# First pieces as plain transfers with casts on ScalarE and VectorE, and x and the weights laid out in pieces

### What is the reference?

```python
mod = jax.nn.silu(c) @ ada_w[l] + ada_b[l]            # ada_w: 1024 x 6144
sh1, sc1, g1, sh2, sc2, g2 = jnp.split(mod, 6, axis=-1)
h = modulate(rmsnorm(x, norm1_g[l]), sh1, sc1)        # h * (1 + scale) + shift
proj = h @ w_in[l]                                    # w_in: 1024 x 2560
xr, gr, q, k, v = jnp.split(proj, splits, axis=-1)
y_rnn = rg_lru_group(xr, gr, ...)                     # conv, gates, scan, * gelu(gr)
y_att = chunk_attention_group(q, k, v, rel_bias[l])
y = jnp.concatenate([y_rnn, y_att], axis=-1) @ w_out[l]
x = x + g1[:, None, :] * y
h = modulate(rmsnorm(x, norm2_g[l]), sh2, sc2)
up = causal_dwconv(h @ w_up[l], ffn_conv_w[l], ffn_conv_b[l])
ug, uv = jnp.split(up, 2, axis=-1)
x = x + g2[:, None, :] * ((jax.nn.silu(ug) * uv) @ w_down[l])
return rmsnorm(x, final_g)
```

### What does the change do?

x and all weights are stored in DRAM so that what one transfer takes is contiguous for each partition. The first four ada_w pieces and the first w_in piece go as f32 on SP's queue into five staging buffers, each in two halves; ScalarE casts the first half of each (blocks 0 to 3) and VectorE the second into wring. x tiles 2 and 3 use memory of staging buffers 3 and 4, and so wait for their casts. The order of transfers is x0, ada 0, ada 1, x1, ada 2, ada 3, w_in 0, x2, x3, small parameters. Statistics, normalisation and h of x tiles 2 and 3 stand at other places in the streams of the three engines.

```diff
-    xT = din("xT", [D, S])
+    x_p = din("x_p", [4, 128, 8, 512])
-    ada_w = din("ada_w", [D, 6 * D])
+    ada_p = din("ada_p", [12, 128, 8, 512])
-    w_in = din("w_in", [D, 2560])
+    win_p = din("win_p", [5, 128, 8, 512])
-    w_out = din("w_out", [D, D])
-    w_up = din("w_up", [D, 2 * DFF])
+    wout_p = din("wout_p", [2, 128, 8, 512])
+    wup_p = din("wup_p", [2 * NFC, 128, 8, 128])
-    w_down = din("w_down", [DFF, D])
+    wdn_p = din("wdn_p", [8, 128, NFC, 128])
...
+    stage = [alloc("stage%d" % i, [128, 8, 512], F32, at=a) for i, a in enumerate((XRP, HY, HY + 16384, QS + 16384, VT))]
...
+        def load_stage(i):
+            src = ada_p[i] if i < 4 else win_p[0]
+            for k in range(2):
+                h.dma_start(out=stage[i][:, 4 * k:4 * k + 4, :], in_=src[:, 4 * k:4 * k + 4, :]).then_inc(sem["f%d" % (2 * i + k)], 16)
         load_xn(0)
+        load_stage(0)
+        load_stage(1)
         load_xn(1)
+        for i in range(2, 5):
+            load_stage(i)
+        for t in (2, 3):
+            e.wait_ge("cast_a", t + 2)
+            e.wait_ge("cast_d", t + 2)
+            load_xn(t)
         for dst, src in ((p_cw, cw), ...
-        e.wait_ge("w3", 16)
-        load_xn(2)
-        load_xn(3)
...
-        for i in range(4):
-            weights(i, ada_v, i)
-        weights(4, win_v, 0)
         e.wait_ge("x7", 16)
         e.wait_ge("mod_mm", 4)
         for i in range(4):
-            weights(i, win_v, i + 1)
+            weights(i, win_p, i + 1)
...
         stats1(0)
         mod_piece(0)
+        mod_piece(1)
         stats1(1)
-        for i in range(1, 4):
-            mod_piece(i)
+        mod_piece(2)
+        mod_piece(3)
         for i in range(VA0):
             ip_part(i, 0, 8)
-            if i == 1:
+            if i == 4:
                 stats1(2)
-            elif i == 4:
+            elif i == 7:
                 stats1(3)
...
+        def cast(i):
+            e.wait_ge("f%d" % (2 * i), 16)
+            h.activation(wring[i][:, 0:4, :], stage[i][:, 0:4, :], AF.Copy).then_inc(sem["cast_a"], 1)
...
         squares1(0)
         norm1(0)
+        cast(0)
+        cast(1)
         squares1(1)
         norm1(1)
+        cast(2)
+        cast(3)
+        cast(4)
+        h1(0, 0, 4)
+        h1(1, 0, 4)
+        squares1(2)
+        norm1(2)
+        squares1(3)
+        h1(2, 0, 4)
+        norm1(3)
+        h1(2, 4, 8)
+        h1(3, 0, 8)
...
+        def cast(i):
+            e.wait_ge("f%d" % (2 * i + 1), 16)
+            h.tensor_copy(wring[i][:, 4:8, :], stage[i][:, 4:8, :]).then_inc(sem["cast_d"], 1)
...
         h1(0)
+        cast(4)
         h1(1)
...
         for i in range(VA0):
+            ip_tile(i)
+            if i == 2:
                 squares1(2)
+            elif i == 5:
                 squares1(3)
+                norm1(2, 0, 4)
+            elif i == 6:
+                norm1(2, 4, 8)
             elif i == 7:
-                norm1(3)
-            ip_tile(i)
+                norm1(3, 0, 4)
+            elif i == 8:
+                norm1(3, 4, 8)
```

More of the change, by code:

```diff
@@ L116 @@
 SEMS = (["c_in", "prm0", "prm", "init", "wab", "wxb", "idn", "tn"] + ["x%d" % i for i in range(8)] + ["w%d" % i for i in range(5)]
-        + ["pre_act", "pre_dve", "n1_sqa", "n1_sqd", "n1_mm", "n1_ln", "n1_rstd", "n1_xn", "n1_ha", "n1_hd"]
+        + ["pre_act", "pre_dve", "n1_sqa", "n1_sqd", "n1_mm", "n1_ln", "n1_rstd", "n1_xn", "n1_ha", "n1_hd", "cast_a", "cast_d"] + ["f%d" % i for i in range(10)]
         + ["mod_mm", "mod_dve", "gm1", "gm2", "etab"]
@@ L164, in build_program @@
     ident = din("ident", [128, 128])
-    w_out = din("w_out", [D, D])
-    w_up = din("w_up", [D, 2 * DFF])
+    wout_p = din("wout_p", [2, 128, 8, 512])
+    wup_p = din("wup_p", [2 * NFC, 128, 8, 128])
     fcw = din("fcw", [128, 44 * 3])
     fcb = din("fcb", [128, 44])
-    w_down = din("w_down", [DFF, D])
+    wdn_p = din("wdn_p", [8, 128, NFC, 128])
     outT = nc.dram_tensor("outT", [D, S], F32, kind="ExternalOutput").ap()
     x2d = nc.dram_tensor("x2d", [D, S], F32, kind="Internal").ap()
[L173 to L177, removed]
     x2_v = x2d.rearrange("(kc p) n -> p kc n", p=128)
-    wdn_v = w_down.rearrange("(kc p) n -> p kc n", p=128)
     off = [B0]
@@ L338, in load_xn @@
             for k in range(2):
-                h.dma_start(out=xn[t][:, 4 * k:4 * k + 4, :], in_=x_v[:, 4 * k:4 * k + 4, cols(t)]).then_inc(sem["x%d" % (2 * t + k)], 16)
+                h.dma_start(out=xn[t][:, 4 * k:4 * k + 4, :], in_=x_p[t, :, 4 * k:4 * k + 4, :]).then_inc(sem["x%d" % (2 * t + k)], 16)
+        def load_stage(i):
+            src = ada_p[i] if i < 4 else win_p[0]
+            for k in range(2):
+                h.dma_start(out=stage[i][:, 4 * k:4 * k + 4, :], in_=src[:, 4 * k:4 * k + 4, :]).then_inc(sem["f%d" % (2 * i + k)], 16)
         load_xn(0)
+        load_stage(0)
+        load_stage(1)
         load_xn(1)
+        for i in range(2, 5):
[4 more added lines that the diff above has]
+            load_xn(t)
         for dst, src in ((p_cw, cw), (p_cb, cb), (p_ba, rba), (p_bx, rbx), (p_lam, rlam),
@@ L355, in load_x @@
             for k in (0, 4):
-                h.dma_start(out=xb[t][k // 4][:], in_=x_v[:, k:k + 4, cols(t)]).then_inc(sem["xr%d" % t], 16)
+                h.dma_start(out=xb[t][k // 4][:], in_=x_p[t, :, k:k + 4, :]).then_inc(sem["xr%d" % t], 16)
         def store_x2(t):
@@ L404, in weights @@
         def weights(slot, src, i):
-            h.dma_start(out=wring[slot][:], in_=src[:, :, i * 512:(i + 1) * 512]).then_inc(sem["w%d" % slot], 16)
-        for i in range(4):
-            weights(i, ada_v, i)
-        weights(4, win_v, 0)
+            h.dma_start(out=wring[slot][:], in_=src[i]).then_inc(sem["w%d" % slot], 16)
         e.wait_ge("x7", 16)
@@ L424, in late_ada @@
                 e.wait_ge("mod_mm", i - 1)
-            weights(4 if i % 2 == 0 else 0, ada_v, i)
+            weights(4 if i % 2 == 0 else 0, ada_p, i)
         def rg_product(u):
@@ L447, in pool_program @@
         e.wait_ge("ip_mm", 48)
-        weights(1, wout_v, 0)
+        weights(1, wout_p, 0)
         rg_product(2)
@@ L455, in pool_program @@
         e.wait_ge("ip_mm", 64)
-        weights(2, wout_v, 1)
+        weights(2, wout_p, 1)
         rg_product(6)
@@ L460, in load_u @@
         def load_u(n):
-            c0 = n % 2 * DFF + n // 2 * 128
             if n >= NU:
                 e.wait_ge("up_mm", up_count(n - NU, 1))
-            h.dma_start(out=uring[n % NU][:], in_=wup_v[:, :, c0:c0 + 128]).then_inc(sem["u%d" % (n % NU)], 16)
+            h.dma_start(out=uring[n % NU][:], in_=wup_p[n % 2 * NFC + n // 2]).then_inc(sem["u%d" % (n % NU)], 16)
         def load_d(m):
-            h.dma_start(out=wd[m][:], in_=wdn_v[:, :, m * 128:(m + 1) * 128]).then_inc(sem["wd%d" % m], 16)
+            h.dma_start(out=wd[m][:], in_=wdn_p[m]).then_inc(sem["wd%d" % m], 16)
         def gate_product(f, k):
@@ L545, in mod_piece @@
             slot = i if i < 4 else 4 if i % 2 == 0 else 0
-            e.wait_ge("w%d" % slot, 16 if i < 4 else 16 * (i // 2) if slot == 4 else 16 * (i // 2 + 1))
+            if i < 4:
+                e.wait_ge("cast_a", i + 1)
+                e.wait_ge("cast_d", i + 1)
+            else:
+                e.wait_ge("w%d" % slot, 16 * (i // 2 - 1) if slot == 4 else 16 * (i // 2))
             e.wait_ge("pre_dve", 2)
@@ L552, in mod_piece @@
             mm.then_inc(sem["mod_mm"], 1)
-        WIN_AT = ((4, 16), (0, 32), (1, 32), (2, 32), (3, 32))
+        WIN_AT = ((4, 0), (0, 16), (1, 16), (2, 16), (3, 16))
         def ip_part(i, ka, kb):
@@ L568, in ip_part @@
             for kc in range(ka, kb):
+                if p == 0:
+                    e.wait_ge("cast_a" if kc < 4 else "cast_d", 5)
                 if t >= 2 or kc < 4:
@@ L656, in out_part @@
                 slot = 1 + m // 4
-                e.wait_ge("w%d" % slot, 48)
+                e.wait_ge("w%d" % slot, 32)
                 e.wait_ge("rg_y", 8)
@@ L803, in norm1, with h1 @@
             h.activation(rstd1[t % 2][:], rstd1[t % 2][:], AF.Exp, scale=-0.5).then_inc(sem["n1_rstd"], 1)
-        def h1(t):
+        def cast(i):
+            e.wait_ge("f%d" % (2 * i), 16)
+            h.activation(wring[i][:, 0:4, :], stage[i][:, 0:4, :], AF.Copy).then_inc(sem["cast_a"], 1)
+        def h1(t, k0, k1):
             e.wait_ge("gm1", 1)
-            for kc in range(4 if t < 2 else 8):
+            for kc in range(k0, k1):
                 e.wait_ge("n1_xn", 8 * t + kc + 1)
@@ L841, in gate_tanh @@
             j = u % 4
+            if u == 0:
+                e.wait_ge("pre_dve", 6)
             if u == 1:
@@ L871, in act_program @@
         h.activation(p_cl, p_cl, AF.Ln, bias=1.0).then_inc(sem["pre_act"], 1)
[L872 to L877, removed]
-        norm1(3)
-        h1(3)
-        e.wait_ge("pre_dve", 6)
         e.wait_ge("pad", 4)
@@ L1008, in dve_program @@
         h.memset(ones_bf[:], 1.0).then_inc(sem["init"], 1)
```

(60 more changed lines are left out.)

### Where does the old version spend its time?

The page is one execution under the profiler, slowest core; times in us unless marked ns, Lnnn a source line. Parts: engine busy times, 40 slices in busy tenths (PEclk is TensorE's granted clock), DMA queues, the critical chain, the costliest instruction groups (busy, mean ns, idle before and its releaser), DMA issues.

```text
span 856.4 us, 12266 instructions; the slowest of 8 cores (848.4 to 856.4 us)
## 1 busy us (share of the span) xinstructions
PE 771.4 (90%) x4189; PEld 368.0 (43%) x4262; DVE 530.2 (62%) x635; ACT 412.1 (48%) x502; POOL 305.2 (36%) x236
## 2 busy tenths in 40 slices
PE   0338999997999999978999999999999999999996
PEld 0113445443444444433444444444444444444585
DVE  1637698675554487967877777777777732116444
ACT  1336459889576777548545454545445420001021
POOL 2002003322205444521453545445453447544400
PEclk9999999999999999989999999999999999999999
DMA  9999909996543101569633344443333179403523
GB/s 182 193 249 168 151 13 130 127 139 147 51 127 120 50 2 47 201 133 262 79 38 37 38 39 42 42 39 38 38 38 38 12 65 188 49 0 99 197 100 99
DMA packets 113340, 81.46 MB, mean 95 GB/s; under 512 B 71808, under 2 KB 93696, under 8 KB 113152
## 3 DMA queue, kind: packets, MB, share of 16 engines
q0 software_dynamic: 88608, 37.52, 38.5%
q1 hardware_dynamic: 24672, 43.15, 15.8%
HBM read 101.40 MB, written 16.78 MB: 138 GB/s over the span
## 4 chain that ended last, share of the span: by engine, by line
PE 70%; DMA 7%; ACT 7%; issue 6%; DVE 5%; POOL 2%; another core or an unknown queue 2%; DVEq 0%; ACTq 0%; POOLq 0%
PE psum L739 32%; PE psum L759 16%; PE psum L574 11%; DMA wring<-ada_w 7%; ACT pbuf L924 3%; PE psum L664 3%; PE psum L577 2%; PE psum L650 2%; PE psum L629 2%; PE psum L632 1%; DVE xn L1028 1%; POOL gbuf L477 1%; ACT h L940 1%; POOL wd L467 1%
## 5 line engine op out<-in xcount | busy, mean ns | idle before, releaser
L739 PE MATMUL psum<-h,uring 128*128 128x512 bf16 x1380 | 303.2, 379 | 4.0 <-ACT h L940 1.6
L739 PEld LDWEIGHTS psum<-h,uring 128*128 128x128 bf16 x1408 | 137.4, 98 | 169.6 <-issue 4.7
L759 PE MATMUL psum<-gbuf,wd 128*128 128x512 bf16 (+1 forms) x870 | 154.1, 336 | 2.6 <-POOL gbuf L477 1.6
L574 PE MATMUL psum<-hy,wring 128*128 128x512 bf16 x499 | 114.5, 387 | 10.7 <-DMA wring<-w_in 8.7
L759 PEld LDWEIGHTS psum<-gbuf,wd 128*128 128x128 bf16 x880 | 86.0, 98 | 69.0 <-issue 2.9
L477 POOL TENSOR_TENSOR gbuf<-cg,cv 128x1024 bf16<-128x1024 f32 x44 | 104.0, 2364 | 20.8 <-DVE cv L1200 20.3
L973 ACT ACTIVATE cg<-psum,prm 128x1024 f32<-128x1024 f32 x44 | 52.9, 1203 | 92.0 <-PE psum L739 87.6
L924 ACT ACTIVATE pbuf<-psum 128x1024 bf16<-128x1024 f32 (+3 forms) x112 | 77.2, 702 | 38.6 <-PE psum L632 27.3
L464 POOL DMA_DIRECT2D uring<-w_up x44 | 39.8, 905 | 152.3 <-PE psum L739 151.4
L1213 DVE SCALAR_TENSOR_TENSOR x2b<-psum,prm,x2b 128x512 f32<-128x512 f32 (+1 forms) x40 | 25.4, 642 | 102.0 <-PE psum L759 102.0
L574 PEld LDWEIGHTS psum<-hy,wring 128*128 128x128 bf16 x512 | 50.2, 99 | 71.0 <-issue 15.1
(11 more groups left out here) (111 smaller groups left out, 874.7 us busy)
## 6 DMA issues: line engine op xcount, KB each, us to landing
wring<-ada_w POOLq DMA_DIRECT2D x12, 1024.0 KB, 13.3
uring<-w_up POOLq DMA_DIRECT2D x44, 256.0 KB, 4.4
xn<-xT SPq DMA_DIRECT2D x8, 1024.0 KB, 16.9
xb<-xT SPq DMA_DIRECT2D x8, 1024.0 KB, 11.6
x2d<-xb SPq DMA_DIRECT2D x8, 1024.0 KB, 10.3
x2b<-x2d SPq DMA_DIRECT2D x8, 1024.0 KB, 13.4
outT<-x2b SPq DMA_DIRECT2D x24, 256.0 KB, 2.6
wd<-w_down POOLq DMA_DIRECT2D x8, 704.0 KB, 24.4
```

The costliest lines, as they stand in the source:

```text
L574: mm = h.matmul(bank(ip_bank(i)), w[:, kc, mc * 128:(mc + 1) * 128], hy[:, kc, cols(t)], start=kc == 0, stop=kc == 7)
L739: mm = h.matmul(bank(b), uring[n % NU][:, kc, :], h2[:, kc, cols(t)], start=kc == 0, stop=kc == 7)
L759: mm = h.matmul(bank(d % 4, TOK[t][1]), wd[m][:, kc, :], gbuf[kc][:, tok(t)], start=kc == 0, stop=kc == NFC - 1)
```

### What were the times without the change?

| | before |
|---|---|
| time, median of 3 | 860.43 us (859.8 to 860.8) |
| profiled execution | 857.96 us, span of its slowest core 856.4 us |
| TensorE busy in the span | 771.4 us (90%) |
| VectorE, ScalarE, GpSimd busy | 530.2, 412.1, 305.2 us |
| chain that ended last | PE 70%, DMA 7%, ACT 7%, issue 6%, DVE 5% |
| GpSimd's queue (software), SP's queue (hardware) | 37.52 MB in 38.5%, 43.15 MB in 15.8% of 16 engines' span |

### What was expected?

Transfers were taken to bound the kernel where the change acts, at the start. 860.4 - 10 (earlier start) + 1 (new order) - 1 (later weights' layout) = 850.4; predicted 850.5 us, range 844 to 855.5.

### Faster or slower?

Run time went down by 1.2%.

| | before | after |
|---|---|---|
| time, median | 860.12 us (858.6 to 860.8, 4 runs) | 849.31 us (847.6 to 849.5, 4 runs) |
| ratio | | 0.9884, 95% interval 0.9858 to 0.9910 |
| profiled execution, span of its slowest core | 857.96 us, 856.4 | 849.47 us, 847.9 |
| TensorE busy in the span | 771.4 us | 772.7 us |
| converting queue | 37.52 MB in 38.5% of 16 engines' span | 32.28 MB in 23.2% |

The kernel is faster by 1.2%: 10.8 us by the medians, 10.0 us by the ratio. Executions in which the cores of one die took longer at a lower clock are left out of all times and ratios.

A forecast was written before the change was run, and what follows sets the result against it.

The forecast's parts named there:

- 9 us from the start: Start of the kernel: some 10 us gained at the first input-projection product, less 1 us left for the new order.
- at most 1 us from the later weights: Later weights, after the start: their new memory layout, hidden behind products, gives at most 1 us.
- plain transfers in one queue from 3 us on at 310 to 360 GB/s: Start: these bring the same 14.7 MB by 44 to 50 us, likeliest 47.
- 14.7 / 58.5 us is 251 GB/s: Start, kernel before: two x tiles and five weight pieces, 14.7 MB, read before the first projection product, at 251 GB/s.
- a single queue would not fall to 230 GB/s: Start: strongest way to slower was one plain queue at about 230 GB/s, w_in at 67 us, time 869; slower 0.03.
- A gain of 10 us: First projection products: the eighth product's data there near 49.5 us against about 61, some 10 us gained.
- 2.3 had been estimated: Cast of the last half piece at the start, the only exposed one: 2,048 columns, 0.58 us per 512, so 2.3 us.
- One microsecond was left for the new order of the streams: Before steady products, tile 8 needing h of x2: same jobs, fed about 9 us earlier; 1 us lost to new order.
- expected little from longer rows: Start transfers: little expected from longer rows beyond plain transfers in one queue bringing the bytes by 44 to 50 us.

### Why was the prediction right, and what in it was not?

The forecast was 850.5 us (844 to 855.5) and the kernel took 849.31: the time and the direction were right. The way there was not. The forecast gave the gain to the rate of plain transfers, with 9 us from the start and at most 1 us from the later weights; measured were some 7 us from the start and 2.4 to 4.8 from the later weights. The errors cancelled, so that it came so near is in part luck.

**The main cause.** Two things make the gain. The first pieces come through one queue, in the order in which they are needed, and the later weights, w_down above all, are stored so that GpSimd asks for one stretch per partition. Taken apart by the ratios to the kernel before:

| kernel | ratio | gain |
|---|---|---|
| the new queue and casts, every array in the old layout | 0.9958 | 3.6 us |
| and x and the first five pieces in the new layout | 0.9940 | 5.2 us |
| and the later weights in the new layout: the change | 0.9884 | 10.0 us |

The forecast gave the start to plain transfers ("plain transfers in one queue from 3 us on at 310 to 360 GB/s"). A kernel that converts all weights in the transfer, as the old one did, but puts x and weights into GpSimd's queue in that order, with the new layout, takes 848.04 us, ratio 0.9875, against 0.9884 for the change itself. Plain transfers and casts by ScalarE and VectorE add nothing to it. The layout alone could not do it: with x and weights still in two queues the kernel took 863.25 us, ratio 1.0052, because x1 landed at 52 us instead of 34. While both queues had work they moved the same number of packets (151 and 151 in 10 us), and the layout made those of the weights twice as large, as read, as those of x. Whether one converting queue would do it in the old layout too was not tried, nor one queue in another order.

**The rate.** The step "14.7 / 58.5 us is 251 GB/s" was a wrong reading. More than 14.7 MB had been moved by then: x2 and x3 had been asked for at 49.26 us, and 1.8 MB of them moved before the first w_in piece was there. Hardly anything moved in the first 4 us, and from 33 to 39 us rows of small parameters took every second turn of the engines. From 39 to 49 us the old kernel's converting transfers wrote 1.55 MB, which is 310 GB/s read. The new kernel reads 335 to 342 in its windows of 10 us from 20 to 50 us, a tenth more and not a third. The Trainium skill ("DMA: Bandwidth & Descriptors", section "Where 436 GB/s comes from") gives about 358 GB/s as what the memory delivers per core; the 350 GB/s that the new kernel showed from 33 to 46 us agrees with that (single slices of 2.75 us show up to 363). The forecast that a single queue would not fall to 230 GB/s held.

**The first product.** A gain of 10 us was forecast, with the data there at 49.5 us (against about 61 before, which would be 11.5). The last half of w_in 0 landed at 51.57 us, since the transfers began later than at 3 us and 0.8 MB of x2 came in between, and its cast took 1.23 us (2.3 had been estimated from ScalarE, which took 1.91; VectorE does the last one). Over the cores' medians the first product moved from 58.2 to 49.8 us, by 8.4. Where these come from: with x2 and x3 asked for only when w_in 0 had landed, and nothing else changed, the first product was at 55.0 us; with the new queue and casts in the old layout at 53.2; the new layout gives the rest.

**What came after it.** One microsecond was left for the new order of the streams. At the first product of the recurrent gates, behind 32 projection tiles, 6.8 us of the 8.4 were left (124.2 to 117.4 us), so 1.6 went. It is not the order that took them: with the old order of statistics and h put back the time was 849.57 us, ratio 0.9888, the same, and the wait for x tiles 2 and 3 is there in either order (6.8 us in one place, 7.5 in four).

**The later layout.** The step that failed outright is "the memory layout of the later weights, hidden behind products, gives at most 1 us". With the later weights in the old layout the new kernel took 853.94 us, ratio 0.9940 against 0.9884, which is 4.8 us, and with w_down alone in the old layout 853.05 us, ratio 0.9936. From the other side it is less: with the layout alone the old kernel reached the first gate product 6.9 us later but took only 4.5 us more, so the later layout gave back some 2.4 (an estimate; the ratio's interval makes it 1.0 to 3.9). The transfers were indeed hidden. What was not hidden is GpSimd, which asks for them: with rows of 512 bytes it stood 7.2 and 6.6 us on the slowest cores of these two kernels before it could ask for the sixth w_down piece, the last two products of the gated MLP stood behind that in its stream, TensorE waited 2.5 and 2.3 us for them and then ran in part at 1.2 GHz instead of 2.4 (granted clock 0.84 and 0.79 in the lowest window of 8 us). The stand differs from core to core, and the slowest of eight sets the time. It was to be seen in the trace before: one request to w_down of 1.34 us that came 6.24 us after the other five, waiting for nothing that the profile shows.

**The sum.** About 6.8 us at the first gate and 2.4 to 4.8 in the down projection are 9.2 to 11.6; the ratio says 10.0 (7.7 to 12.2) and the medians 10.8. The two profiled executions differ by 8.5 us, which is 6.8 and 1.7: in that execution of the old kernel the longest down projection took 156.6 us against 154.9, and other kernels with the old w_down showed 159.0 to 159.7.

**The first pieces' layout.** The forecast expected little from longer rows. With the queue and casts of the new kernel and everything in the old layout the first gate came at 121.1 us; with x and the first five pieces in the new layout, and the later weights still in the old one, at 117.8. So they were worth some 3 us at the start once everything was in one queue. By the ratios (0.9958 and 0.9940) it is 1.6 us, and their intervals overlap.

### What carries over to other kernels?

Put what the engines wait for at the start into one queue, in the order of need, and ask for it all at once: two queues took turns packet by packet here, whatever the packets' size, so long rows on one of them starve the other, and a request that waited for a landing left a gap of over 3 us. Put small parameters last, since each of their rows takes a turn too. Try such a queue before giving up the conversion in the transfer; here the conversion cost nothing. Lay weights out so that one transfer is one stretch per partition even where the transfers are hidden, because the engine that asks for them is not, and put no work that TensorE waits for behind a run of requests in its stream.

### What was not expected of the hardware?

- A better memory layout made a kernel slower (1.0052) while two queues were busy: with packets of 7.3 KB written in the converting queue, x's 4.2 MB took until 52 us, with packets of 1 KB until 34. In both the two queues moved equal numbers of packets: 151 and 151 in 10 us, 427 and 423 in 5.
- Converting f32 to bf16 in the transfer showed 170 GB/s written over 13 us, 340 read, beside 331 to 350 for plain transfers of f32.
- 705 packets of small parameters, 0.01 MB in all, held the converting queue to 0.72 MB in 6 us; it wrote 1.55 MB in the 10 us behind them.
- A request on GpSimd for a piece of 704 KB took 1.35 us with 2,816 rows and 0.56 us with one stretch per partition; with the rows, the sixth request in a run stood between 1.3 us and 7.7 us.
- One idle time of 2.52 us of TensorE in the down projection went with a down projection longer by 4.3 us; the granted clock was 0.95 and 0.84 in the two windows of 8 us from there on.
